# The first stage of a hybrid recurrent and mixture-of-experts layer: load order, and where the first block's input projection runs

**Profile.** How to read it: one execution, slowest core, us unless ns; L and a number is a source line. 1 busy time by engine, 2 the same in 40 slices (tenths; PEclk the granted TensorE clock), 3 DMA queues, 4 the chain that set the end, 5 groups by cost and what they waited for, 6 DMA issues and landing times.

```text
span 1709.7 us, 22023 instructions
## 1 busy us (share of the span) xinstructions
PE 1636.9 (96%) x7911; PEld 1348.6 (79%) x7911; DVE 1391.5 (81%) x1115; ACT 1212.4 (71%) x1112; POOL 231.9 (14%) x154
## 2 busy tenths in 40 slices
PE   4899999997999889999999999999999999999995
PEld 1788788785888768888888888888888888888884
DVE  2777888789424879898888898988888989888896
ACT  3688878885213267778777777787777777877774
POOL 0400000003001302210202102102022021020010
PEclk9999999998999999999999999999999999999998
DMA  9324443433648279999999999999999999999995
GB/s 348 97 81 130 158 132 117 136 123 117 242 165 363 75 276 383 373 383 398 374 399 382 363 406 376 381 405 365 402 381 364 405 380 373 404 368 401 374 361 219
DMA packets 107656, 512.09 MB, mean 300 GB/s; under 512 B 11434, under 2 KB 37704, under 8 KB 56400
## 3 DMA queue, kind: packets, MB, share of 16 engines
q1 hardware_dynamic: 99968, 483.39, 72.4%
q0 software_dynamic: 7632, 27.92, 5.8%
HBM read 479.76 MB, written 31.52 MB: 299 GB/s over the span
## 4 chain that ended last, share of the span: by engine, by line
PE 88%; DVE 6%; SPq 2%; ACT 1%; issue 1%; DMA 0%; POOL 0%; ACTq 0%; DVEq 0%; POOLq 0%
PE psum L1521 14%; PE psum L1513 13%; PE psum L1515 13%; PE psum L1567 7%; PE psum L1574 7%; PE psum L1569 7%; PE psum L1268 6%; PE psum L1269 5%; PE psum L1270 5%; PE psum L1376 2%; PE psum L1377 2%; PE psum L1378 2%; PE psum L1554 2%; SPq L301 1%; DVE one_hot L1133 1%
## 5 line engine op out<-in xcount | busy, mean ns | idle before, releaser
L1155 DVE TENSOR_TENSOR part_l<-raw,part_h 128x2048 fp32r<-128x2048 f32 x380 | 847.5, 2285 | 56.9 <-ACT part_h L579 56.0
L579 ACT ACTIVATE part_h<-raw 128x2048 fp32r<-128x2048 f32 x384 | 720.8, 1917 | 161.7 <-PE psum L1521 90.8
L1513 PE MATMUL psum<-part_h,xgT_h 128*128 128x512 f32 x1024 | 284.7, 395 | 1.5 <-DVE xgT_l L1216 1.2
L1521 PE MATMUL psum<-part_l,xgT_h 128*128 128x512 f32 x1024 | 280.3, 390 | 0.6 <-DVE part_l L1155 0.5
L1515 PE MATMUL psum<-part_h,xgT_l 128*128 128x512 f32 x1024 | 279.8, 390 | 0.0
L1521 PEld LDWEIGHTS psum<-part_l,xgT_h 128*128 128x128 f32 x1024 | 192.3, 188 | 42.2 <-DVE part_l L1155 1.8
L1515 PEld LDWEIGHTS psum<-part_h,xgT_l 128*128 128x128 f32 x1024 | 192.8, 188 | 40.8
L1513 PEld LDWEIGHTS psum<-part_h,xgT_h 128*128 128x128 f32 x1024 | 189.5, 189 | 38.3 <-DVE xgT_l L1216 1.4
L1567 PE MATMUL psum<-part_h,hidT_h 128*128 128x512 f32 x512 | 157.7, 389 | 1.6 <-DVE hidT_l L1167 1.6
L1569 PE MATMUL psum<-part_h,hidT_l 128*128 128x512 f32 x512 | 157.6, 389 | 0.0
L1574 PE MATMUL psum<-part_l,hidT_h 128*128 128x512 f32 x512 | 136.8, 389 | 0.0
(11 more groups left out here) (256 smaller groups left out, 2274.1 us busy)
## 6 DMA issues: line engine op xcount, KB each, us to landing
raw<-in_exp_w_gate_dram SPq DMA_DIRECT2D x128, 1024.0 KB, 6.8
raw<-in_exp_w_up_dram SPq DMA_DIRECT2D x128, 1024.0 KB, 6.7
raw<-in_exp_w_down_dram SPq DMA_DIRECT2D x128, 1024.0 KB, 8.9
ada_piece<-in_ada_w_dram SPq DMA_DIRECT2D x16, 1024.0 KB, 6.7
ada_buf<-in_ada_w_dram SPq DMA_DIRECT2D x8, 1024.0 KB, 13.0
u_raw<-in_a_w_in_dram SPq DMA_DIRECT2D x10, 512.0 KB, 3.7
g_raw<-in_a_w_in_dram SPq DMA_DIRECT2D x10, 512.0 KB, 8.4
y_scr<-y_h POOLq DMA_DIRECT2D x10, 512.0 KB, 3.8
```

The source lines that it names most:

```text
L579: return nc.scalar.activation(dst, src, ACT.Identity)
L1155: v.tensor_tensor(part_l[slot][:], raw[slot][:], part_h[high][:].bitcast(F32), ALU.subtract).then_inc(sem["part_l_ready"], 1)
L1513: mm(dst, xgT_h[slot][:, i, :], wh[:, f, :], start=(i == 0), stop=False)
L1521: last = mm(dst, xgT_h[slot][:, i, :], wl[:, f, :], start=False, stop=(i == CHUNKS - 1))
```

**Starting point.**

| what | us |
|---|---|
| time, median of 3 | 1711.63 (1711.34 to 1714.26) |
| time of the profiled execution | 1711.4 |
| its span in the profile | 1709.7 |
| TensorE busy | 1636.9 (96%) |
| VectorE busy | 1391.5 (81%) |
| ScalarE busy | 1212.4 (71%) |
| GpSimd busy | 231.9 (14%) |

**Computes.**

```python
def rms_norm(x, g):
    return x * lax.rsqrt(jnp.mean(x * x, axis=-1, keepdims=True) + EPS) * g
def modulate(x, shift, scale):
    return x * (1.0 + scale) + shift

mod   = silu(c)     @ ada_w + ada_b                  # 1024 -> 6 x 1024
mod_c = silu(c_ctx) @ ada_w[:, :2 * 1024] + ...      # shift and scale only
h_lat = modulate(rms_norm(x,   norm_mix_g), mod[0],   mod[1])    # 1024 tokens x 1024
h_ctx = modulate(rms_norm(ctx, norm_mix_g), mod_c[0], mod_c[1])  #  256 tokens x 1024
z_lat = h_lat @ w_in                                 # 1024 -> 2 x 1280: g and u
u_lat = centred_dwconv(z_lat[..., D_RNN:]);  u_ctx = centred_dwconv(h_ctx @ w_in[:, D_RNN:])
# then gates, a recurrent scan in both directions, the output projection,
# a second norm and the expert-choice mixture of experts (16 experts), a last norm
```

**Change tried.**

- The ten small row loads are issued from ScalarE's DMA queue, and SP's queue begins with the modulation weights.
- SP loads all eight pieces first, then `x` tiles 0 to 3, `u_raw`, `x` tiles 4 to 7, `ctx`, `g_raw`, the gate weights.
- Roots and `normed` come for tiles 0-1, 2-3, 4-7, 8-9; VectorE normalises after the modulation columns. The last squares of ScalarE stand between `hf` groups.
- `hf` has 8 buffers, not 4. `split_g(0)` and `split_gate(0)` stand between the last groups on ScalarE and VectorE.
- TensorE makes the `u` products of group n - 3 right behind the turns of group n, for all three segments.

```diff
-    NH = 4
+    NH = 8
@@ sync
-            for dst, row, src, n in small:
-                sp.dma_start(dst[row:row + n, :], src).then_inc(sem["small_loaded"], 16)
-
             for k in range(KD):
                 load_ada1(k)
-                if k % 2:
-                    load_x(k // 2)
+            for t in range(4):
+                load_x(t)
             load_u(0)
             for t in range(4, NT):
                 load_x(t)
-            load_g(0)
             for t in range(NT, NT + NCT):
                 load_x(t)
+            load_g(0)
             load_gate(0)
@@ scalar
+            for dst, row, src, n in small:
+                act.dma_start(dst[row:row + n, :], src).then_inc(sem["small_loaded"], 16)
...
-            for t in range(NT + NCT):
-                if t == 4:
-
-                    split_u(0)
+            def square(t):
                 act.wait_ge(x_loaded[t], 16)
                 nc.scalar.activation(junk[:], xbuf[:, t, :], ACT.Square, accum_out=stat[:, 0, t:t + 1]).then_inc(sem["squares_done"], 1)
                 act.wait_ge(sem["squares_done"], t + 1)
...
+            def root(lo, hi):
+                act.wait_ge(sem["ident_ready"], 2)
+                nc.scalar.activation(stat[:, 1, lo:hi], stat[:, 0, lo:hi], ACT.Sqrt, scale=1.0 / D,
+                                     bias=eps[:]).then_inc(sem["rms_done"], 1)
+
+            def modulate(n):
+                g, k = groups[n]
+                w = SEGS[g][1]
                 b = 1 if g == 2 else 0
+                if n == 0:
+                    act.wait_ge(sem["mod_col_ready"], 3)
                 act.wait_ge(sem["x_turned"], n + 1)
                 if n >= NH:
                     act.wait_ge(sem["hT_l_ready"], n - NH + 1)
                 nc.scalar.activation(hf[:, n % NH, 0:w], bank(4 + n % 4)[:, 0:w], ACT.Identity, scale=scale1[:, b, k:k + 1],
                                      bias=mod_col[:, b, k:k + 1]).then_inc(sem["hf_ready"], 1)
 
+            for lo in (0, 2):
+                square(lo)
+                square(lo + 1)
+                root(lo, lo + 2)
+            split_u(0)
+            square(4)
+            modulate(0)
+            square(5)
+            modulate(1)
+            modulate(2)
+            square(6)
+            modulate(3)
+            modulate(4)
+            square(7)
+            root(4, 8)
+            for n in range(5, KD):
+                modulate(n)
+            square(8)
+            square(9)
+            root(8, 10)
+            for n in range(KD, 2 * KD + 2):
+                modulate(n)
             split_g(0)
+            modulate(2 * KD + 2)
             split_gate(0)
+            for n in range(2 * KD + 3, len(groups)):
+                modulate(n)
@@ vector
-            normed(0, 4, 0)
             dve.wait_ge(sem["mod_turned"], 1)
...
+            normed(0, 2, 0)
+            normed(2, 4, 1)
             split_u(0)
-            normed(4, 8, 1)
...
-                if n == 3:
-                    normed(8, 10, 2)
-
-            split_g(0)
-            split_gate(0)
+                if n == 4:
+                    normed(4, 8, 2)
+                elif n == KD:
+                    normed(8, 10, 3)
+                elif n == 2 * KD + 3:
+                    split_g(0)
+                elif n == 2 * KD + 5:
+                    split_gate(0)
@@ tensor
+            LAG = 3
+            pe.wait_ge(sem["mod_col_ready"], 1)
+
+            def first_u(n):
+                g, k = groups[n]
+                lo, w = SEGS[g]
+                pe.wait_ge(sem["wu_l_ready"], 1)
+                pe.wait_ge(sem["hT_l_ready"], n + 1)
+                wh, wl = wu_h[:, k, :], wu_l[:, k, :]
+                mm(pu[:, lo:lo + w], wh, hT_h[:, k, lo:lo + w], start=(k == 0), stop=False)
+                mm(pu[:, lo:lo + w], wl, hT_h[:, k, lo:lo + w], start=False, stop=False)
+                return mm(pu[:, lo:lo + w], wh, hT_l[:, k, lo:lo + w], start=False, stop=(k == KD - 1))
+
             for n, (g, k) in enumerate(groups):
...
                 last.then_inc(sem["x_turned"], 1)
-                if g:
...
+                if n >= LAG:
+                    first_u(n - LAG)
+            for n in range(len(groups) - LAG, len(groups)):
+                last = first_u(n)
+            last.then_inc(sem["u_done"], 1)
...
-            mixer_block(0, segs_done=2)
+            mixer_block(0, u_found=True)
```

More of the change, by code:

```diff
@@ L1232, in scaled @@
                 lo, hi = groups_fin[part]
-                dve.wait_ge(sem["rms_done"], 3 + part + 1)
+                dve.wait_ge(sem["rms_done"], 4 + part + 1)
                 v.reciprocal(stat[:, 0, lo:hi], stat[:, 1, lo:hi]).then_inc(sem["rstd_ready"], 1)
-                dve.wait_ge(sem["rstd_ready"], 3 + part + 1)
+                dve.wait_ge(sem["rstd_ready"], 4 + part + 1)
                 for t in range(lo, hi):
@@ L1300, in _, with mixer_block @@
                 last.then_inc(sem["x_turned"], 1)
-                if g:
[L1303 to L1315, removed]
+                if n >= LAG:
[3 more added lines that the diff above has]
+            last.then_inc(sem["u_done"], 1)
+            def mixer_block(n, u_found=False):
                 project = lambda out_ap, wh, wl, lo, w: three(out_ap, [
                     ((wh[:, k, :], wl[:, k, :]), (hT_h[:, k, lo:lo + w], hT_l[:, k, lo:lo + w])) for k in range(KD)])
[L1318 to L1322, removed]
+                if not u_found:
+                    pe.wait_ge(sem["wu_l_ready"], n + 1)
+                    wait_past(pe, sem["conv_done"], n * 6)
+                    for lo, w in SEGS:
+                        last = project(pu[:, lo:lo + w], wu_h, wu_l, lo, w)
+                    last.then_inc(sem["u_done"], 1)
                 if 1 <= n <= N_ADA:
```

**Forecast.** Loads, then the element-wise chain, bound the first stage, with VectorE's order afterwards: first hf 12.7 us earlier, 4 given back by interleaving, 8.7 us less at u, so 1711.6 - 8.7, about 1703.0 us, range 1699.5 to 1707.0.

**After the run.** About level: a run takes 0.19% less time than it did.

| | us |
|---|---|
| changed kernel, median | 1709.68 (1707.27 to 1712.95) |
| kernel before, beside it | 1712.86 (1711.34 to 1714.26) |
| ratio, 95% interval | 0.9981 (0.9973 to 0.9989) |
| profiled execution and its span | 1709.84, 1708.1 |

The kernel became 3.2 us faster; 8.7 us were forecast. The timeline of the changed kernel answers to the earlier trace rows. Columns are start us, us, engine, line, operation and, in brackets, idle time before it and what ended it.

The account below looks back on a forecast made before the run.

Parts of the forecast that it names:

- The large loads start 3.7 us earlier: Start of the first stage: the first large load moves from 4.48 to about 0.8, so x tile 3 lands at about 28.4.
- First hf at 32: First stage, ScalarE: after square, root, normalisation, turns and one more square, the first hf comes at 32, 12.7 us earlier.
- VectorE's order is what stands in the way behind the first hf: First stage after the first hf: VectorE's sequence runs to 61.3, u complete near 62.6; interleaving gives back 4 of 12.7 us.
- scaling tiles 4 to 7: VectorE, after five groups paced by interleaved squares until about 40: this scaling takes 2.9 us, to 43.
- long groups: VectorE after 43: four groups at about 1.03 us, tiles 8 and 9 (1.8) to 49, seven groups to 56.
- eight short groups with the two splits: End of VectorE's sequence, from 56: eight groups at about 0.43 us and two splits (1.9 us), to 61.3.
- The lower clock: TensorE, first stage: 152 operations need 47.5 us from 31, ending at 78.5, 7 us later, for 1718.8; slower had 0.03.
- Everything later shifts by the same: After u of the first stage: all later work hangs on u through TensorE and shifts by the same 8.7 us.

**Why the prediction was wrong.**

The direction was right, the size was not: 8.7 us less were forecast, 3.2 were measured. The change has two halves: the loads (the ten small rows on ScalarE's queue, the modulation weights first) and the order of the work on the engines. The main cause of the outcome: the 3.2 us come from the loads, and the new order of the work costs more than it gives. Positions below are the start of the copy of u, the first block's input projection, and of the same copy in the second block, each from one profile. With the loads changed alone and the old order kept, the kernel took 1708.58 us against 1712.73 before (second block's u 4.57 us earlier); with the new order alone and the old loads it took 1714.10 (1.74 us later); together they gave 1709.68 (2.66 us earlier). Against the kernel before, the whole change and the loads alone have overlapping intervals; that the whole is behind rests on the positions in the traces and on the new order alone, whose interval (1.0002 to 1.0021) lies above one. Against the loads alone, the new order put u 0.7 us later and the second block 1.9; the 1.2 between them are a fall of TensorE's clock whose cause stays open (below).

Step by step:

- **The large loads start 3.7 us earlier: right.** They start 3.65 us earlier. Moving only the ten small rows to ScalarE's queue gave 3.21 of the loads' 4.57 us.
- **First hf at 32: wrong by 2.75 us, the largest miss; measured 34.75.** (`hf` is ScalarE's first output behind the turned tokens.) In the old order with the new loads, tile 3 was there at 29.15, not 28.4. In the new order its square came only at 30.27, because the early root pulled a load of ScalarE's table (1.28 us at 27.61) in between the squares; the sum had none. The Trainium skill, "ScalarE: Activation LUTs", section "What ACT_TABLE_LOAD costs", gives about 1283 ns for such a load, and about 2.66 us for the switch together with a drain. The trace's 1.28 us agrees with the load; it shows no drain, as the root starts at 28.90, right behind, so the measured 1.3 us stands here. And the first turns came behind a wait of TensorE of 7.1 us, at its lower clock, 3.65 us for the first sixteen where 1.97 were measured at the full one, with TensorE kept busy through the wait by unused transposes; there the first `hf` came at 34.32, 0.4 us earlier.
- **VectorE's order is what stands in the way behind the first hf: the step whose mechanism failed.** 30.6 us were put from the first `hf` to u, 32.7 were measured, and 26.5 when the old order was kept. With the products of u three groups behind the turns, each group of the second segment takes TensorE four turns and three products, 1.13 us at the full clock, in front of the next turns, and ScalarE waits for TensorE. In the old order TensorE needs the same 1.13 us there, but its turns are four groups ahead, and VectorE set the pace at 1.02 us. In size this stretch came out right, by luck: from the end of scaling tiles 4 to 7 to the last of the long groups 13 us were put down to VectorE, and 12.8 were measured (46.5 to 59.3) with TensorE in the lead. The 2.1 us were lost at two other terms of the sum. Scaling tiles 4 to 7 took 3.88 us instead of 2.9, with GpSimd at work beside it; it ended at 46.5 instead of 43, and TensorE waited 3.0 us for it. Its clock fell, and the turns of the next group started 2.19 us later. The eight short groups with the two splits took VectorE 7.0 us (59.3 to 66.3) instead of 5.3: the splits took it 2.30 instead of 1.9, and ScalarE's own split of the weights of g (1.05 us at 59.02), which the sum did not have, stood in front of the 19th group. With the two splits behind the last group it took 31.4 us from the first `hf` to u.
- **The lower clock was named only as a way to the slow side, through the whole stage, for 7 us.** It came in parts: 0.50 in 30 to 35, 0.66 in 45 to 50, 0.75 in 65 to 68. Keeping TensorE busy with unused transposes through its two long waits kept the clock at 1.00 and brought u 1.3 us forward; the second block came 2.5 us forward, and the kernel took 1707.38 us against 1712.73 before. In the old order the same filling won nothing (1709.49 against 1711.99, where that kernel without it had 1708.58 against 1712.73), though there it left a part of the lower clock in place.
- **Everything later shifts by the same: wrong by 1.2 us here.** In the profile of the changed kernel u was complete 3.87 us earlier, the second block only 2.66. VectorE's splits of the weights of g (1.42 us at 62.36) and of the gates (0.88 at 64.77) stood in front of the last groups, TensorE waited 1.06 and 0.54 us, and the first six products of g ran at the lower level, start to start 0.43 instead of 0.23 us: 6 x 0.20 = 1.2. Why the clock fell there stays open: with nearly the same waits, of 1.06 and 0.55 us, the new order with the old loads ran these products at the full clock, and with TensorE kept busy earlier in the stage, behind waits of 1.05 and 0.54 us, they did so too. In both, as in the old order, the two positions moved by the same amount. With the two splits put behind the last group u came 1.0 us and the second block 1.5 us earlier (1707.91 us), again at the full clock. The Trainium skill, "TensorE: Matmul & The Clock Gate", section "Back-to-back issue gap", gives the gap between two products at the lower level as the number of columns over 1.2 GHz, an estimate of 427 ns for 512 columns. The trace's 0.42 to 0.43 us agrees.

In sum: 8.7 forecast, less 2.75 for the first `hf`, less 2.1 for the stretch behind it, less 1.2 in the products of g, is 2.65, which is the 2.66 of the second block. These are positions in one execution of each kernel. Of the remaining 0.5 us to the measured 3.2 nothing can be said: single executions of the changed kernel spread over 5.7 us.

**What to carry to other kernels.**

An early start of the first element-wise step is worth only what is left at the step that ends the stage: take the pace of each engine under the new order, TensorE's as well, before counting it. Work that is spread out to fill waits leaves TensorE with gaps, and what it does behind a gap can run at the lower clock, as it did here behind waits of 7.1 and 3.0 us. Behind waits of 1.06 and 0.54 us it did so in one kernel and not in two others; so read the granted clock of short windows around every wait, and don't take one profile for the rule. When a change has a load half and an order half, time each alone.

**What the runs showed of the hardware that was not expected.**

- Ten small loads, 79 KB in all, on a second queue beside 1 MB loads landed much later: TensorE waited for the last one until 13.28 us, against 5.7 us when they were alone in front on the same queue as the large ones. They were all issued by 5.1. The Trainium skill, "DMA: Bandwidth & Descriptors", section "Queues, rings and completion order", says that a DMA engine serves its queues in turn, a packet at a time. The rows' late landing agrees with their sharing the DMA engines with the large loads, but no run here shows the turns themselves.
- Around a wait of TensorE of 3.0 us (43.6 to 46.6) the clock in the window from 45 to 50 was granted at 0.66; with the wait filled by 26 transposes that nobody reads, it stayed at 1.00.
- The same `tensor_scalar` over a 128x1024 tile takes VectorE 0.7 us alone (four in 2.74 at 35.15 in the kernel before, with GpSimd idle) and 0.97 us in the mean of the four at 42.64 in the changed kernel (3.88 in all), where GpSimd worked on `act_h` from 42.67 to 45.32. GpSimd was slower there too: 0.88 us for one (three in 2.65), and 0.62 at 48.59 with VectorE's scaling over.
